# Ada projection in blocks of 1,024 columns: one 256-column strip for each column tile of TensorE

### What does this kernel compute?

```python
cond = silu(c)                                  # 9 sequences x 2048
for layer in range(2):
    mod = cond @ ada_w[layer] + ada_b[layer]    # ada_w[layer]: 2048 x 6144
    shift, scale, gate = split(mod, 3)          # 2048 columns each
    h = rms_norm(x, norm_w[layer]) * (1 + scale) + shift
    out = even_mixer(h, ...) if layer == 0 else odd_mixer(h, ...)
    x = x + gate * out                          # x: 256 prompt + 64 sample tokens x 2048
```

### What was edited?

An ada set S is now 1,024 columns. Each column tile j holds its own 256 columns and accumulates them over all 16 row tiles k, so that a chunk is one row tile of 1,024 columns (in layer 0's first four sets: 512 shift and 512 scale columns). There is one evacuation, one select (36 columns of `sel` in place of 9) and one bias step per set: 12 in place of 48. In the opening all 16 chunks of set 0 come first, then the first three weight quarters; VectorE scales both pairs of x by the norm before the select. In the stages the select of a set stands between the two halves of a quarter. Some loops are unrolled. Abridged:

```diff
-ADA_AT = {1: [0, 0, 4, 8, 10, 12, 14, 16, 16], 2: [0, 3, 6, 8, 10, 12, 14, 16, 16], 3: [0, 3, 6, 8, 10, 12, 14, 16, 16]}
+GS = GA // 4
+ADA_AT = {1: [0, 0, 0, 4, 7, 10, 13, 16, 16], 2: [0, 3, 6, 9, 12, 14, 16, 16, 16], 3: [0, 3, 6, 9, 12, 14, 16, 16, 16]}
+ADA_LOAD = {1: [0, 4, 4, 7, 10, 13, 16, 16, 16], 2: ADA_AT[2], 3: ADA_AT[3]}
+ADA_END = {sg: ADA_AT[sg].index(16) - 1 for sg in ADA_AT}
+NORMED_AT = {sg: ADA_END[sg] - 1 for sg in ADA_AT}
...
-    sel = sb("sel", [P, NSEQ])
+    sel = sb("sel", [P, 4 * NSEQ])
...
+    def ada_src(G, s):
+        S, k = G // 4, 4 * (G % 4) + s
+        if S < GS:
+            return w_ada[0][:, k, :].rearrange("p (z c) -> p z c", z=3)[:, 0:2, 512 * S:512 * S + 512]
+        c = 4 * UC * S % (3 * D)
+        return w_ada[4 * UC * S // (3 * D)][:, k, c:c + 4 * UC]
...
-        for G in range(4):
-            for s in range(4):
-                load_ada_chunk(4 * G + s)
-            if G:
-                load_early(G - 1)
+        for cc in range(16):
+            load_ada_chunk(cc)
+        for n in range(3):
+            load_early(n)
...
+        def piece(cc, buf):
+            k = cc % 16
+            for j in range(4):
+                last = mm(bank[0][32 * j:32 * j + 32, 0:UC], cond[:, k, :], buf[:, j, :],
+                          start=(k == 0), stop=(k == 15), skip_group_check=True)
+            last.then_inc(ada_used, 1)
...
-            for j in range(4):
-                last = mm(bank[0][32 * j:32 * j + 32, 0:UC], cond[:, QK * s + j, :], buf[:, j, :],
-                          start=(s == 0), stop=(s == 3), skip_group_check=True)
-            last.then_inc(ada_used, 1)
+            piece(cc, buf)
...
+                if m and between is not None:
+                    ada_select(between)
...
-                last = mm(ps[:, NSEQ * m:NSEQ * m + NSEQ], rows[:, m * P:m * P + P], sel[:],
-                          start=True, stop=True)
+                last = mm(ps[:, 4 * NSEQ * m:4 * NSEQ * m + 4 * NSEQ], adas[:, m * P:m * P + P], sel[:], start=True, stop=True)
...
+        for G in range(1, 4):
+            ada_first(G)
         pe.wait_ge(vecs_done, 1)
-        ada_select(0, first=True)
-        ada_first(1)
-        ada_select(1)
+        ada_select(0)
         pe.wait_ge(xc_act, KC)
-        early_quarter(0, range(0, 2))
-        ada_first(2)
-        ada_select(2)
-        early_quarter(1, range(0, 2))
-        ada_first(3)
-        ada_select(3)
         for n in range(2):
-            early_quarter(n, range(2, 4))
+            early_quarter(n)
...
-            if U < U_OUT0 and q == 1:
-                ada_select(U + 8, bank[0][:, UC:UC + 2 * NSEQ])
+            if U < U_OUT0 and q == 1 and U % 4 == 3:
+                ada_select((U + 8) // 4, bank[0][:, UC:UC + 8 * NSEQ])
...
         token_norm(0)
+        for j in range(2):
+            first_normed(j)
         mod_first(0)
-        mod_first(1)
-        first_pair(0)
+        first_tiles(0)
+        split_early(0)
         low_part(0, 0, 0)
-        split_early(0)
-        mod_first(2)
+        low_part(0, 1, 1)
         split_early(1)
-        mod_first(3)
-        first_pair(1)
-        low_part(0, 1, 1)
         split_early(2)
```

More of the change, by code:

```diff
@@ L66 @@
 BOFF = 2 * NA - NA // 2
-ADA_COL = [g // 2 + 8 * (g % 2) for g in range(GA)]
-ADA_AT = {1: [0, 0, 4, 8, 10, 12, 14, 16, 16], 2: [0, 3, 6, 8, 10, 12, 14, 16, 16], 3: [0, 3, 6, 8, 10, 12, 14, 16, 16]}
+GS = GA // 4
[3 more added lines that the diff above has]
+NORMED_AT = {sg: ADA_END[sg] - 1 for sg in ADA_AT}
 MID = [(U, q) for U in range(U_MID, U_OUT0) for q in range(4)] + [
@@ L76 @@
 ADA1_AT = N0 + MID.index((U_OUT0 + 1, 0))
-GAP = (40, 41, 42)
 LN_AT, SCAN_AT = [35, 46, 58, 70], [37, 47, 59, 71]
@@ L153, in hybrid_step_kernel @@
     adaw_gap = [sb(f"adaw_gap{n}", [P, 4, QK, UC], F32, o_acts + (C_Y * T + n * 4 * QK * UC) * 4) for n in range(2)]
-    adas_gap = [sb(f"adas_gap{n}", [P, UC], F32, o_acts + (16 * T + 704 + n * UC) * 4) for n in range(2)]
     cond = sb("cond", [P, KC, 32])
@@ L316, in head_step, with ada_dst @@
         return divmod(n - (H0 - 1), 5)
-    def ada_done(sg, j):
-        return [g for g in range(4) if ADA_AT[sg][j] < 4 * g + 4 <= ADA_AT[sg][j + 1]]
+    def ada_src(G, s):
[4 more added lines that the diff above has]
+        return w_ada[4 * UC * S // (3 * D)][:, k, c:c + 4 * UC]
+    def ada_dst(buf, G):
+        return buf.rearrange("p (a b) c -> p a (b c)", a=2) if G < GA else buf.rearrange("p k c -> p (k c)")
     def loop(eng, n, body, *steps):
@@ L363, in _, with load_ada @@
         sp.dma_start(xnat[0:NS, 2, :], a["x_sample"].rearrange("b j d -> (b j) d")).then_inc(s_xin, 16)
-        def load_ada(G, col, layer):
+        def load_ada(G):
             for s in range(4):
                 sp.wait_ge(ada_used, 4 * G - 3 + s)
-                sp.dma_start(adaw[:, s], w_ada[layer][:, QK * s:QK * s + QK, ds(col, UC)]).then_inc(s_aq[s], 16)
+                sp.dma_start(ada_dst(adaw[:, s], G), ada_src(G, s)).then_inc(s_aq[s], 16)
         def load_ada_chunk(cc):
@@ L379, in load_ada_chunk @@
             buf, landed = (ada1[s][:], s_a1) if G == 1 else (ada2[s][:], s_a2) if G and G % 2 == 0 else (adaw[:, s], s_aq)
-            sp.dma_start(buf, w_ada[0][:, QK * s:QK * s + QK, ds(ADA_COL[G] * UC, UC)]).then_inc(landed[s], 16)
+            sp.dma_start(ada_dst(buf, G), ada_src(G, s)).then_inc(landed[s], 16)
         def load_early(n):
@@ L393, in load_unit @@
                 sp.dma_start(raw[:, q], w[:, QK * q:QK * q + QK, ds(col, UC)]).then_inc(s_wq[q], 16)
-        for G in range(4):
-            for s in range(4):
-                load_ada_chunk(4 * G + s)
-            if G:
-                load_early(G - 1)
+        for cc in range(16):
+            load_ada_chunk(cc)
+        for n in range(3):
+            load_early(n)
         for n in range(NE):
             if n < NE - NA:
-                at_ = ADA_AT[n // NA + 1]
+                at_ = ADA_LOAD[n // NA + 1]
                 for cc in range(at_[n % NA], at_[n % NA + 1]):
@@ L415, in _ @@
             if q == 3 and U < U_OUT0:
-                load_ada(U + 8, (U + 8) % 24 * UC, (U + 8) // 24)
+                load_ada(U + 8)
             if n == ADA1_AT + 1:
-                load_ada(34, 10 * UC, 1)
+                load_ada(34)
             sp.wait_ge(lo_ready, n - 3)
@@ L431, in out0 @@
                     if q == 3:
[L432 to L435, removed]
+                        load_ada(33 + 2 * i + p)
                     sp.wait_ge(lo_ready, 4 * U + q - 3)
                     sp.dma_start(raw[:, q], w_out0[:, QK * q:QK * q + QK, ds((2 * i + p) * UC, UC)]).then_inc(s_wq[q], 16)
-        with sp.Fori(1, 3) as i:
-            out0(i)
+        out0(1)
+        out0(2)
         sp.wait_ge(h_ready, 2 * KC)
@@ L443, in _, with load_ada_last @@
             for s in range(4):
-                sp.dma_start(adaw_gap[n][:, s], w_ada[1][:, QK * s:QK * s + QK, (17 + n) * UC:(18 + n) * UC])\
-                    .then_inc(s_ag[n], 16)
+                sp.dma_start(ada_dst(adaw_gap[n][:, s], 41 + n), ada_src(41 + n, s)).then_inc(s_ag[n], 16)
         out0(3)
+        def load_ada_last(i):
+            for s in range(4):
+                sp.wait_ge(ada_used, i * 4 + 4 * 43 - 3 + s)
+                sp.dma_start(adaw[:, s:s + 1].rearrange("p o k c -> p o (k c)"),
+                             w_ada[1][:, ds(i * 4 + s - 4, 1), 5 * 4 * UC:6 * 4 * UC]).then_inc(s_aq[s], 16)
         def in1(i, ada):
@@ L452, in in1 @@
                     if ada and k == 3 and q == 3:
-                        load_ada(43 + i, (19 + i) * UC, 1)
+                        if isinstance(i, int):
+                            load_ada(43)
+                        else:
+                            load_ada_last(i)
                     sp.wait_ge(lo_ready, 4 * U + q - 3)
                     sp.dma_start(raw[:, q], w_in1[:, QK * q:QK * q + QK, ds(k * D + i * UC, UC)]).then_inc(s_wq[q], 16)
-        with sp.Fori(0, 5) as i:
+        in1(0, True)
+        with sp.Fori(1, 5) as i:
             in1(i, True)
@@ L486, in _ @@
         for j in range(4):
-            select(sel[:], [[-1, NSEQ]], -32 * j, 1, ALU.not_equal, 1.0)
+            select(sel[:, NSEQ * j:NSEQ * j + NSEQ], [[-1, NSEQ]], -32 * j, 1, ALU.not_equal, 1.0)
         g.memset(ones[:], 1.0).then_inc(consts, 1)
@@ L613, in ada_accumulate_gap @@
             for s in range(4):
-                for j in range(4):
-                    last = mm(bank[1 + 2 * n][32 * j:32 * j + 32, 0:UC], cond[:, QK * s + j, :], adaw_gap[n][:, s, j, :],
-                              start=(s == 0), stop=(s == 3), skip_group_check=True)
-                last.then_inc(ada_used, 1)
+                piece(4 * (41 + n) + s, adaw_gap[n][:, s])
         def unit(U, par, oph, opl, need, pairs=False):
@@ L657, in ada_accumulate @@
         def ada_accumulate(G, landed=None):
-            pe.wait_ge(ada_out, G)
+            if G % 4 == 0:
+                pe.wait_ge(ada_out, G // 4)
```

(198 more changed lines are left out.)

### What does the profiler show before the change?

The page is one execution under the profiler, slowest core; times in us unless marked ns, Lnnn a source line. Parts: engine busy times, 40 slices in busy tenths (PEclk is TensorE's granted clock), DMA queues, the critical chain, the costliest instruction groups (busy, mean ns, idle before and its releaser), DMA issues.

```text
span 1387.5 us, 26490 instructions
## 1 busy us (share of the span) xinstructions
PE 1340.7 (97%) x10410; PEld 1238.1 (89%) x10410; DVE 744.3 (54%) x1496; ACT 585.2 (42%) x899; POOL 82.6 (6%) x161
## 2 busy tenths in 40 slices
PE   6699999999999999999999899999999999999997
PEld 3488888888898989888999799999999999999996
DVE  2344567655577777767444754435445345454441
ACT  4252336455655455656323543333333323333331
POOL 5000002000001110110000000000000000000011
PEclk9799999999999999999999999999999999999998
DMA  9799978654456767667889264646556444544551
GB/s 297 246 337 344 299 258 256 198 154 150 162 190 211 252 213 221 215 206 262 258 275 343 80 202 140 209 139 207 174 162 209 138 150 138 157 149 150 167 166 32
DMA packets 264165, 281.56 MB, mean 203 GB/s; under 512 B 9690, under 2 KB 260035, under 8 KB 263443
## 3 DMA queue, kind: packets, MB, share of 16 engines
q1 hardware_dynamic: 258050, 258.58, 59.3%
q0 software_dynamic: 5744, 21.51, 4.7%
q10 hardware_dynamic: 282, 0.23, 0.1%
HBM read 269.66 MB, written 12.47 MB: 203 GB/s over the span
## 4 chain that ended last, share of the span: by engine, by line
PE 93%; DVE 3%; ACT 2%; issue 1%; DMA 1%; ACTq 0%; POOL 0%; POOLq 0%; DVEq 0%
PE pproj L634 16%; PE pproj L635 15%; PE pproj L636 15%; PE pproj L652 7%; PE pproj L654 7%; PE pproj L653 7%; PE bank L662 4%; PE pproj L703 3%; PE pproj L705 2%; PE pproj L704 2%; PE bank L681 2%; PE bank L715 1%; PE pproj L748 1%; PE bank L911 1%; DVE hl L1672 1%
## 5 line engine op out<-in xcount | busy, mean ns | idle before, releaser
L634 PE MATMUL pproj<-hh,wh 128*128 128x320 f32 x1216 | 379.0, 312 | 4.4 <-DVE hl L1672 4.4
L636 PE MATMUL pproj<-hh,wl 128*128 128x320 f32 x1216 | 376.9, 310 | 0.0
L635 PE MATMUL pproj<-hl,wh 128*128 128x320 f32 x1216 | 376.8, 310 | 0.0
L1576 DVE TENSOR_TENSOR wl<-raw,wh 128x1024 fp32r<-128x1024 f32 x180 | 219.6, 1224 | 276.9 <-ACT wh L1137 274.5
L1137 ACT ACTIVATE wh<-raw 128x1024 fp32r<-128x1024 f32 x180 | 190.3, 1058 | 344.7 <-PE pproj L636 338.1
L634 PEld LDWEIGHTS pproj<-hh,wh 128*128 128x128 f32 x1216 | 229.3, 189 | 9.9 <-issue 8.1
L635 PEld LDWEIGHTS pproj<-hl,wh 128*128 128x128 f32 x1216 | 229.4, 189 | 0.0
L636 PEld LDWEIGHTS pproj<-hh,wl 128*128 128x128 f32 x1216 | 229.3, 189 | 0.0
L652 PE MATMUL pproj<-hh,wh 128*128 128x320 f32 x640 | 206.4, 323 | 0.0
L654 PE MATMUL pproj<-hh,wl 128*128 128x320 f32 x640 | 198.2, 310 | 0.0
L653 PE MATMUL pproj<-hl,wh 128*128 128x320 f32 x640 | 198.1, 310 | 0.0
(11 more groups left out here) (333 smaller groups left out, 1658.4 us busy)
## 6 DMA issues: line engine op xcount, KB each, us to landing
adaw<-in_ada_w SPq DMA_DIRECT2D x152, 512.0 KB, 7.5
raw<-in_odd_w_in SPq DMA_DIRECT2D x128, 512.0 KB, 3.7
raw<-in_even_w_in SPq DMA_DIRECT2D x104, 512.0 KB, 4.7
ada<-in_ada_w SPq DMA_DIRECT2D x32, 512.0 KB, 8.8
raw<-in_even_w_out SPq DMA_DIRECT2D x32, 512.0 KB, 6.6
raw<-in_odd_w_out SPq DMA_DIRECT2D x32, 512.0 KB, 3.3
s<-in_state_hgrn POOLq DMA_DIRECT2D x8, 512.0 KB, 5.9
out_sh_s<-s POOLq DMA_DIRECT2D x8, 512.0 KB, 4.5
```

The source lines that it names most:

```text
L634: mm(out, wh[:, q, k, cs], oph[:, kk, :], start=(kk == 0), stop=False)
L635: mm(out, wh[:, q, k, cs], opl[:, kk, :], start=False, stop=False)
L636: last = mm(out, wl[:, q, k, cs], oph[:, kk, :], start=False, stop=(kk == KC - 1))
L1576: tt(wl[:, q], raw[:, q], wh[:, q].bitcast(F32), ALU.subtract).then_inc(lo_ready, 1)
```

### How long did it take before?

| | before |
|---|---|
| median of 3 runs | 1389.16 us (1387.4 to 1390.44) |
| profiled execution, its own time | 1389.12 us |
| span in the trace | 1387.5 us |
| TensorE busy (PE) | 1340.7 us, 97% |
| VectorE, ScalarE busy | 744.3 us (54%), 585.2 us (42%) |
| share of the chain that ended last: PE | 93% |
| of it ada matmuls (L662 + L681), selects (L715) | 4% + 2%, 1% |
| DMA read | 269.66 MB, mean 203 GB/s over the span |

### Did it help?

| | before | after |
|---|---|---|
| median | 1389.26 us (1387.4 to 1390.44, 4 runs) | 1382.47 us (1380.04 to 1383.12, 4 runs) |
| span of the profiled execution | 1387.5 us | 1381.3 us |
| TensorE (PE) busy | 1340.7 us | 1326.7 us |
| matmul records of the selects, busy | 184, 23.8 us; 8 more, 1.0 us | 48, 6.4 us |

A forecast was written before the change was run, and what follows sets the result against it. The prediction took TensorE to bound the kernel nearly everywhere (busy 97% of the span). It took 11 us for the selects and 11 us for the opening from 1389 us, giving 1367 us, range 1357 to 1378.

The forecast's parts named there:

- The opening: Before the first stage's ada matmuls: one chain ends it 12 to 14 us earlier, 11 us of it counted.
- TensorE's stops for the h of the next stage: In each stage, late select stops TensorE some 5 us; with late opening, low clock, about 1394 us; chance of slower 0.04.
- The selects: Outside the opening, 33 fewer selects in TensorE's chain at 0.34 us each give 11 us.
- the sum itself: Whole kernel: what leaves TensorE's queue leaves the time; 1389 - 11 - 11 = 1367 us.
- a small price for wider selects: At the 12 selects that stay: being wider may take back under 1 us.

### Why was the prediction wrong?

The direction was right; the size was not. Three steps carried the forecast of 1367 us.

The opening: one chain of select, bias and scale in place of four was to end it 12 to 14 us earlier, of which 11 us were counted. It gave 9.8 us by the first stage's ada matmuls (58.62 for 68.39 us). Its first quarter starts at 49.74 us, where 44 us had been forecast: TensorE got the last ada chunk only at 43.98 us, where its landing was put at 38 to 39 us, because four chunks go into buffers that TensorE frees only from 32 us on. These are the issue of the four transfers and the matmuls of the last of them:

```profile
33.29 2.93 SPq L389 DMA_DIRECT2D adaw<-in_ada_w  x4
...
43.98 0.64 PE L629 MATMUL bank<-adaw,cond 128*32 128x256 f32 x8 [1.83 <-DMA adaw<-in_ada_w]
```

The DMA windows of the kernel after show that the transfers waited (stretch, length, PE busy us (records), PEclk, DMA share, GB/s):

```profile
25.00:30.00 5.00, 5.00 (x17) 1.00 1.03 355
30.00:35.00 5.00, 5.00 (x36) 1.00 0.19 49
35.00:40.00 5.00, 5.00 (x74) 1.00 0.89 272
```

TensorE's stops for the h of the next stage, which the forecast had named as the way to no gain at all (some 5 us each), came to 2.50, 1.39 and 2.82 us, where the kernel before had none, 0.49 and 2.13 us. No run makes the opening's change alone; its share is read from the traces.

The selects: 33 of them at 0.34 us were to give 11 us outside the opening. That holds in the main, once nothing eats it: the kernel with the late wait taken away reaches the first quarter behind stage 3 at 173.03 us, 12.3 us ahead of the kernel before, where 11 us and nine selects would make 14 us. It reaches the last `y` transposes at 1355.43 us, 22.1 us ahead (1377.52). Between the two lie 9.8 us, where the other 24 selects would make 8.2 us. Putting 36 selects' worth of matmuls back, in the wider form, cost 19.4 us. That this kernel takes 1366.95 us, the forecast's own figure, is partly luck: the opening came out smaller than counted and the later part larger.

The step that failed is the sum itself, which had only gains and a small price for wider selects. It said that what leaves TensorE's queue leaves the time, and did not ask what the change puts into the queue: new waits of TensorE behind the opening and the stages stood in it at nothing. **The main cause of the shortfall is a wait**: the change moved TensorE's wait for the bias step from the loop over the middle units into the common accumulation, where it also comes right behind a select in each of two later places. TensorE then stands still for 4.41 and 4.00 us until VectorE, busy with the unit's results and the next unit's low part, has added the bias, and runs at a granted clock of 0.50 to 0.54 for 3.7 us after it. With this wait taken away at these two places, and at one more where TensorE had not stopped, the kernel took 1366.95 us in place of 1382.47 us; with it taken away at the first alone, 1372.62 us. The same wait added to the kernel before, with nothing else, made it 52.3 us slower, in eight stops of 4.1 to 4.9 us.

That TensorE had other work ready did not help. The weights of the next unit's first three quarters were split by then, but the ada matmuls stood first. The Trainium skill, page "PSUM — Partial Sum Buffer", section "Engine vs sequencer instructions", says that matmuls start and complete in program order. The trace agrees: between 680.24 us, where the select ends, and 684.65 us no matmul starts.

The main cause of the gain that was measured is the opening and the missing selects together: 11.7 us ahead at 173.63 us, 14.5 us at 604 us, of which 6.2 us are left at the end. A remainder needs another cause: the kernel without the late wait is 15.5 us faster than the one with it, while the two stops with their clock make up 6.2 + 6.5 = 12.7 us in the traces. The other 3 us lie ahead of both stops, in the same instructions. The first quarter starts 0.6 us later with the wait (49.74 for 49.12 us), behind constants that landed 2.2 us later (14.71 for 12.49 us). Another 2.6 us come from the clock: both kernels stop for 2.8 us at the end of stage 3, and behind it the one with the wait shows a granted clock of 0.66 from 170 to 180 us, the other 1.00. The late wait is not the cause of either, since the kernel without it and with each select repeated four times shows the late landing (14.50 us) and the low clock (0.70 from 180 to 190 us) as well. So the traces give the two stops a price of 12.7 us. These are profiles of one execution of each kernel; why landing and clock differ between them, and whether the medians hold the other 3 us for the same reason, is not shown.

### What carries over to other kernels?

When a wait moves into a helper, list every place that calls the helper and ask at each how long ago the awaited step was queued on its own engine: the wait was free where half a unit's matmuls or more lay between select and accumulation, and cost 6 to 7 us where none did. A saving on the bounding engine counts only if nothing is put in front of its queue that depends on the tail of another engine's queue. A wait that the profile calls "issue" can be a semaphore wait; look which instruction of another engine ends just before the stop does.

### What did the runs show of the hardware?

The same 512 KB chunks moved faster in longer pieces. Ada weights and early weight quarters are read in pieces of 1 KB before; after, set 0's ada chunks are read in pieces of 2 KB. The windows from 20 to 25 us, the kernel before and then the kernel after (stretch, length, PE busy us (records), PEclk, DMA share, GB/s):

```profile
20.00:25.00 5.00, 5.00 (x18) 1.00 1.10 348
```

```profile
20.00:25.00 5.00, 5.00 (x18) 1.00 1.06 383
```

383 in place of 348 GB/s is 10% more. In the same window the four kernels of the experiments show 348 GB/s with the opening of before and 384 to 393 GB/s with that of after. The Trainium skill, page "Perfetto Trace Analysis", section "DMA Optimizations", says that transfers below 2 KB carry much overhead each and that larger ones use the memory's bandwidth better; the two traces agree, though no run changed the piece size alone.

A shorter stop can have the low clock behind it, and need not: after a stop of 2.82 us, which ended at 173.63 us in the kernel after, the granted clock was 0.66 from 170 to 180 us; after the same stop of 2.83 us, ended at 173.03 us in the kernel without the late wait, it was 1.00.

A stop of 4.0 to 4.4 us cost TensorE half as much again by the clock behind it, 6.2 to 6.5 us in all by the places in the traces and 6.5 us by the eight stops added to the kernel before.
